# Summing the experts' rows on one Trainium2 core: fold and turn as identity products on TensorE, gate on ScalarE, last token block by halves

## The chip, the cores and the metric

The kernel runs on one core of a Trainium2 chip. The metric is the device time of one execution in microseconds (us), the median of the runs shown. A profile comes from one further execution of the same program; its span runs from the first instruction to the last.

## The reference, cut to what matters

Two transformer blocks over 512 tokens of width 1024, fp32. The first ends in a mixture of 64 experts, of which each token uses 8. What is computed around the change:

```
g = g / sum(g) * 2.5                       # gates of the 8 chosen experts of a token
out = swiglu(t[tok], w1[e], w3[e], w2[e]) * g   # one row per pair of token and expert
routed = segment_sum(out, tok)             # sum of the 8 rows of each token
x = x + gate2 * (routed + shared)          # gate2: one value per column of the model
# then the second block: h @ mla_w_in, ... on x
```

In the kernel the expert rows stand in DRAM (`yrows`, called expert_rows in the profile), eight rows of 1024 values for each token, already gated per pair. `X` holds the result transposed: the partitions are model columns (8 tiles of 128), the free dimension the 512 tokens. The shared expert has been added to X before.

## The kernel before, in words

Each engine has one program, made of stages in the order in which `@stage(...)` appends them. An engine runs its own instructions in order and waits for others by semaphores. Weights come as chunks of 128x1024 through a ring of four buffers; ScalarE rounds each to its high part (`split_act`, L191), VectorE takes the low part (`split_dve`, L196), and every linear layer is three products per tile (L289 to L291). Three chunks are split ahead of their use.

The stage changed here stands between the last expert block and the second transformer block. There are four token blocks (tb) of 128 tokens. For one block the eight rows of a token are 8 x 1024 values in a partition; they are loaded as four transfers n = 4 tb to 4 tb + 3, each of two rows (1 MB, 8 KB contiguous a partition), into `YG`, which has room for eight such transfers. They are issued on the SP queue (L2254 to L2259); transfer n waits until n - 7 have been used (`yg_used`). Behind them on the same queue stand the weight loads of the next layer (L2261 on).

VectorE (L2398 to L2408): the first two transfers are added to `YA` (128x2048), then `back(tb - 1)` brings the block before into X, then the third and fourth transfers are added, and the two halves of YA are folded to `YF` (128x1024), which gives the block to TensorE (`ya_whole`). `back` (L2385) is eight instructions: X = PSUM x gate column + X, each 128x128, in two halves of four model tiles. A `drain` stands before an instruction of VectorE that reads what the one before wrote.

TensorE (L2410 on): eight transposes of 128x128 a block against the identity, four to PSUM bank 2 (half 0) and four to bank 3 (half 1), with a signal `ya_t` after each half; the next block waits for `ya_read`, which `back` gives.

Then ScalarE casts the eight tiles of X to `HTh` (L2450, tiles 0 to 3 after the first half of the last block, 4 to 7 after the second), VectorE takes `HTl` (L2456, behind three small instructions L2436, L2437 on `lamc`), and the layer `mla_in` begins with its products L289, tile by tile as HTl comes.

Of the kernel before, what the change touches and what calls it, by code (L numbers as in the profile page):

```python
# [6 lines left out]
ALU = mybir.AluOpType  # L7
# [6 lines left out]
P = 128  # L14
D = 1024
S = 512
DT = D // P
NB = S // P
# [78 lines left out]
def build(nc, wstream, wada, cvec, consts, cols, rbias, positions, wexp, wrouter, lists, xT, out, first=True, second=True):  # L97
    with ExitStack() as ctx:
        sems = {}

        def sem(name):
            if name not in sems:
                sems[name] = ctx.enter_context(nc.semaphore(name))
            return sems[name]
# [51 lines left out]
        def stage(engine):  # L156
            def add(f):
                programs[engine].append(f)
                return f
            return add  # L160
# [734 lines left out]
        if first:  # L895
# [1340 lines left out]
            def _(sp):  # L2236
# [17 lines left out]
                for n in range(NB * 4):  # L2254
                    if n >= 8:
                        sp.wait_ge(yg_used, n - 7)
                    sp.dma_start(YG[:, n % 8 * 2:n % 8 * 2 + 2, :].rearrange("p k d -> p (k d)"),
                                 yrows.rearrange("(b p k) d -> b p (k d)", p=P, k=8)[n // 4][:, n % 4 * 2 * D:(n % 4 + 1) * 2 * D]
                                 ).then_inc(yg_in[n % 8], 16)  # L2259
# [120 lines left out]
                    split_dve(dve, EXPERT1 + c)  # L2380


            @stage("dve")
            def _(dve):
                def back(tb):  # L2385
                    for half in range(2):
                        dve.wait_ge(sem("ya_t"), 2 * tb + half + 1)
                        for m in range(4):
                            x = X[:, 4 * half + m, tb * P:(tb + 1) * P]
                            last = nc.vector.scalar_tensor_tensor(  # L2390
                                out=x, in0=PS[:, 2 + half, m * P:(m + 1) * P],
                                scalar=cond[:, 40 + 4 * half + m:41 + 4 * half + m], in1=x, op0=ALU.mult, op1=ALU.add)
                        last.then_inc(sem("ya_read"), 1)
                def rows(n):
                    dve.wait_ge(yg_in[n % 8], 16 * (n // 8 + 1))
                    return YG[:, n % 8 * 2:n % 8 * 2 + 2, :].rearrange("p k d -> p (k d)")

                for tb in range(NB):  # L2398
                    ya = YA[:, tb % 2, :]
                    nc.vector.tensor_tensor(ya, rows(4 * tb), rows(4 * tb + 1), ALU.add).then_inc(yg_used, 2)  # L2400
                    if tb:
                        back(tb - 1)
                    for n in (2, 3):
                        dve.drain()
                        nc.vector.tensor_tensor(ya, ya, rows(4 * tb + n), ALU.add).then_inc(yg_used, 1)
                    dve.drain()
                    nc.vector.tensor_tensor(YF[:, tb % 2, :], ya[:, 0:D], ya[:, D:2 * D], ALU.add).then_inc(sem("ya_whole"), 1)
                back(NB - 1)  # L2408

            @stage("pe")  # L2410
            def _(pe):
                for tb in range(NB):
                    pe.wait_ge(sem("ya_whole"), tb + 1)
                    for half in range(2):
                        if tb:
                            pe.wait_ge(sem("ya_read"), 2 * (tb - 1) + half + 1)
                        for m in range(4):
                            mm = nc.tensor.transpose(PS[:, 2 + half, m * P:(m + 1) * P],
                                                     YF[:, tb % 2, (4 * half + m) * P:(4 * half + m + 1) * P], const("ident"))
                        mm.then_inc(sem("ya_t"), 1)  # L2420


# [623 lines left out]
```

## Time and profile before

| what | value |
|---|---|
| median of 3 runs | 2460.19 us (2456.32 to 2464.57) |
| the profiled execution: its own time | 2464.23 us |
| its span | 2462.4 us |
| mean granted TensorE clock | 0.966 |
| TensorE (PE) busy | 2273.2 us, 92% |
| VectorE (DVE) busy | 1580.2 us, 64% |
| ScalarE (ACT) busy | 1197.2 us, 49% |
| transfers YG<-expert_rows | 16 of 1024 KB, median 15.3 us to landing |

PE stands for the matmuls, PEld for weight loads that lie beside them. A clock of 1.00 is 2.4 GHz, of 0.50 it is 1.2 GHz. Times of rows are in us from the start of the span. In a row of the timeline stand start, duration (of the whole run of like instructions where the count is over 1), engine, line, operation and tiles, and in brackets how long the engine had been idle and which instruction ended the wait. SPq is the SP queue's issue of a transfer.

### The profile page before, as it was taken

To read this page: it belongs to the slowest core of one execution; us is meant where nothing else is said; L and a number is where in the kernel's file an instruction comes from. 1 tells how busy PE (TensorE), PEld (TensorE's weight loads), DVE (VectorE), ACT (ScalarE), POOL (GpSimd) and SP (SyncE) were. 2 spreads that over 40 slices of the span, in tenths; PEclk is the share of its full clock that TensorE was granted. 3 is DMA by queue.
4 is the path that set the end of the run, shared out by engine and by line. 5 is a ranking of instruction groups with operands and counts; after the bars stand their busy time and mean duration, and the time that the engine had idled before them with its cause. 6 is when DMAs were issued, how large, how long until landed. Compare 5 with 4: busy or idle time off the path is not lost.

```text
span 2462.4 us, 30817 instructions
## 1 busy us (share of the span) xinstructions
PE 2273.2 (92%) x10172; PEld 1764.7 (72%) x10172; DVE 1580.2 (64%) x2431; ACT 1197.2 (49%) x1766; POOL 236.2 (10%) x355
## 2 busy tenths in 40 slices
PE   6998998899999999983899899999999888999997
PEld 4776675678888888862666688887778556888875
DVE  7789656799999999977665643333452677333335
ACT  4432434488888888872335332333222673232322
POOL 0000000133333333321000000000020000000000
PEclk8999999999999999996899999999999999999999
DMA  8521132699999999986220222323222102322332
GB/s 317 197 95 60 48 133 90 240 356 390 388 375 397 389 385 379 373 312 264 109 77 1 68 94 96 100 94 103 94 77 94 35 10 76 103 94 94 102 103 77
DMA packets 97374, 424.04 MB, mean 172 GB/s; under 512 B 20305, under 2 KB 20561, under 8 KB 70496
## 3 DMA queue, kind: packets, MB, share of 16 engines
q1 hardware_dynamic: 76096, 384.63, 42.3%
q0 software_dynamic: 19648, 34.72, 3.8%
q10 hardware_dynamic: 1504, 3.10, 0.3%
q8 instruction: 69, 1.13, 0.2%
q14 instruction: 57, 0.47, 0.1%
HBM read 421.81 MB, written 39.45 MB: 187 GB/s over the span
## 4 chain that ended last, share of the span: by engine, by line
PE 78%; DVE 11%; issue 4%; ACT 3%; DMA 2%; DVEq 2%; SPq 0%; POOLq 0%; ACTq 0%; POOL 0%
PE PS L289 22%; PE PS L290 22%; PE PS L291 22%; PE PS L642 3%; PE PS L1860 2%; PE PS L664 2%; DVE wl L196 1%; PE PS L653 1%; DVEq L1209 1%; DVE M L1206 1%; DMA ada_wa<-wada 1%; DVE X L568 1%; PE PS L1885 1%; ACT wh L191 1%; DMA YG<-expert_rows 1%
## 5 line engine op out<-in xcount | busy, mean ns | idle before, releaser
L196 DVE TENSOR_TENSOR wl<-raw,wh 128x1024 fp32r<-128x1024 f32 x239 | 292.6, 1225 | 394.4 <-ACT wh L191 388.1
L289 PE MATMUL PS<-HTh,wh 128*128 128x512 f32 x1248 | 505.8, 405 | 34.3 <-DVE HTl L594 19.3
L290 PE MATMUL PS<-HTl,wh 128*128 128x512 f32 x1248 | 492.8, 395 | 0.0
L291 PE MATMUL PS<-HTh,wl 128*128 128x512 f32 x1248 | 492.2, 394 | 0.0
L196 DVE TENSOR_TENSOR wl<-eraw,wh 128x1024 fp32r<-128x1024 f32 x384 | 459.0, 1223 | 21.6 <-ACT wh L191 17.8
L191 ACT ACTIVATE wh<-raw 128x1024 fp32r<-128x1024 f32 x239 | 251.8, 1056 | 395.7 <-PE PS L291 370.7
L191 ACT ACTIVATE wh<-eraw 128x1024 fp32r<-128x1024 f32 x384 | 396.1, 1055 | 17.1 <-PE PS L291 12.7
L289 PEld LDWEIGHTS PS<-HTh,wh 128*128 128x128 f32 x1248 | 238.5, 191 | 101.1 <-issue 35.9
L290 PEld LDWEIGHTS PS<-HTl,wh 128*128 128x128 f32 x1248 | 239.2, 192 | 50.9 <-issue 3.4
L291 PEld LDWEIGHTS PS<-HTh,wl 128*128 128x128 f32 x1248 | 238.4, 191 | 51.2
L289 PE MATMUL PS<-wh,XTh 128*128 128x512 f32 x536 | 224.3, 419 | 5.2 <-DVE wl L2049 2.7
L290 PE MATMUL PS<-wl,XTh 128*128 128x512 f32 x536 | 213.5, 398 | 0.0
L291 PE MATMUL PS<-wh,XTl 128*128 128x512 f32 x536 | 212.9, 397 | 0.0
L289 PE MATMUL PS<-AFh,wh 128*128 128x512 f32 x352 | 141.1, 401 | 0.0
L290 PE MATMUL PS<-AFl,wh 128*128 128x512 f32 x352 | 139.6, 396 | 0.0
L291 PE MATMUL PS<-AFh,wl 128*128 128x512 f32 x352 | 139.5, 396 | 0.0
L289 PEld LDWEIGHTS PS<-wh,XTh 128*128 128x128 f32 x536 | 101.6, 189 | 26.8 <-DVE wl L2049 4.1
L875 ACT ACTIVATE AFh<-AFf 128x512 f32 x44 | 27.8, 632 | 189.6 <-DVEq L885 189.6
L291 PEld LDWEIGHTS PS<-wh,XTl 128*128 128x128 f32 x536 | 101.4, 189 | 24.7
L290 PEld LDWEIGHTS PS<-wl,XTh 128*128 128x128 f32 x536 | 101.8, 190 | 18.5
L289 PE MATMUL PS<-wh,HHh 128*128 128x512 f32 x268 | 106.1, 396 | 3.7 <-DVE HHl L2371 2.8
L290 PE MATMUL PS<-wl,HHh 128*128 128x512 f32 x268 | 106.3, 397 | 0.0
(407 smaller groups left out, 3378.5 us busy)
## 6 DMA issues: line engine op xcount, KB each, us to landing
eraw<-wstream SPq DMA_DIRECT2D x192, 1024.0 KB, 7.6
raw<-wstream SPq DMA_DIRECT2D x240, 512.0 KB, 3.3
YG<-expert_rows SPq DMA_DIRECT2D x16, 1024.0 KB, 15.3
ada_w<-wada SPq DMA_DIRECT2D x28, 512.0 KB, 5.2
eraw<-wexp SPq DMA_DIRECT2D x9, 1024.0 KB, 7.2
ada_wb<-wada SPq DMA_DIRECT2D x2, 2048.0 KB, 15.4
ada_g<-wada SPq DMA_DIRECT2D x2, 2048.0 KB, 10.5
X<-xT SPq DMA_DIRECT2D x4, 512.0 KB, 7.6
```

The lines of the kernel that those rows point to most:

```text
L191: nc.scalar.activation(wh[:, ci % RING, :], src, ACT.Copy).then_inc(split_high, 1)
L196: nc.vector.tensor_tensor(wl[:, ci % RING, :], src, wh[:, ci % RING, :].bitcast(F32), ALU.subtract).then_inc(split_done, 1)
L289: nc.tensor.matmul(o, lh, rh, start=start, stop=False)
L290: nc.tensor.matmul(o, lh, rl, start=False, stop=False)
L291: return nc.tensor.matmul(o, ll, rh, start=False, stop=stop)
L568: nc.vector.tensor_tensor(x(m), x(m), sq[:, 1, :], ALU.subtract).then_inc(cen, 1)
L642: mm = nc.tensor.matmul(PS[:, sbank(u, m), 0:P * (j + 1)], q[:, j * P:(j + 1) * P], k[:, 0:P * (j + 1)], start=x == 0, stop=x == len(prods ...
L653: mm = nc.tensor.transpose(PS[:, 4 + u % 2, kb * P:(kb + 1) * P], E_[:, u % 3, 0, kb * P:(kb + 1) * P], const("ident"))
L664: mm = nc.tensor.matmul(o, values(h, kb), Pt[:, u % 2, kb * P:(kb + 1) * P], start=kb == 0, stop=kb == j)
L875: nc.scalar.activation(ah(n, i), a_[:, n % 2, :], ACT.Copy).then_inc(s_h, 1)
L1206: nc.vector.max(M8[:], acc)
L1860: mm = nc.tensor.transpose(PS[:, 2 + m // 4, (m % 4) * P:(m % 4) * P + P], XG[:, n % 4, m * P:(m + 1) * P], const("ident"))
```

## The change

In blocks 0 to 2 VectorE no longer folds: it gives the whole of YA (128x2048) to TensorE after a drain, and TensorE makes for each 128 columns of the result two accumulating products, YA part 0 and YA part 1 against the identity, which fold and turn at once. ScalarE (a new stage, put ahead of its casts L2450) multiplies each 128x128 of PSUM by its gate column into `YB`; VectorE's `back` becomes one add of 4 x 128 columns per half, from YB into X. Block 3 is loaded by halves of the columns: n = 12 and 13 bring columns 0 to 511 of the eight rows, n = 14 and 15 columns 512 to 1023, in pieces of 2 KB; the last comes as two parts, the second waiting until ten transfers have been used, into the semaphore of buffer 0. VectorE sums and folds each half by itself to YF, and TensorE transposes each half as before. Semaphore `ya_scaled` is counted on the shared `norm_scaled`.

```diff
@@ sp @@
                     if n >= 8:
                         sp.wait_ge(yg_used, n - 7)
+                    if n >= NB * 4 - 4:
+                        half, k0 = n % 4 // 2, n % 2 * 4
+                        src = yrows.rearrange("(b p k) d -> b p k d", p=P, k=8)[NB - 1]
+                        for a, g in ((0, 4),) if n < NB * 4 - 1 else ((0, 2), (2, 2)):
+                            if a:
+                                sp.wait_ge(yg_used, 10)
+                            sp.dma_start(YG[:, n % 8 * 2:n % 8 * 2 + 2, :].rearrange("p k (j d) -> p (k j) d", j=2)[:, a:a + g, :],
+                                         src[:, k0 + a:k0 + a + g, half * 512:half * 512 + 512]
+                                         ).then_inc(yg_in[n % 8 if a == 0 else 0], 16)
+                        continue
@@ act, dve @@
+            YB = place("YB", [P, 2, 2, 512], 5120)
+            ya_scaled, ys0 = tally("norm_scaled", 2 * NB)
+            @stage("act")
+            def _(act):
+                for tb in range(NB):
+                    for half in range(2):
+                        act.wait_ge(sem("ya_t"), 2 * tb + half + 1)
+                        if tb >= 2:
+                            act.wait_ge(sem("ya_read"), 2 * (tb - 2) + half + 1)
+                        for m in range(4):
+                            op = nc.scalar.activation(YB[:, tb % 2, half, m * P:(m + 1) * P], PS[:, 2 + half, m * P:(m + 1) * P],
+                                                      ACT.Copy, scale=cond[:, 40 + 4 * half + m:41 + 4 * half + m])
+                        op.then_inc(ya_scaled, 1)
-                def back(tb):
-                    for half in range(2):
-                        dve.wait_ge(sem("ya_t"), 2 * tb + half + 1)
-                        for m in range(4):
-                            x = X[:, 4 * half + m, tb * P:(tb + 1) * P]
-                            last = nc.vector.scalar_tensor_tensor(
-                                out=x, in0=PS[:, 2 + half, m * P:(m + 1) * P],
-                                scalar=cond[:, 40 + 4 * half + m:41 + 4 * half + m], in1=x, op0=ALU.mult, op1=ALU.add)
-                        last.then_inc(sem("ya_read"), 1)
+                def back(tb, halves=(0, 1)):
+                    for half in halves:
+                        dve.wait_ge(ya_scaled, ys0 + 2 * tb + half + 1)
+                        x = X[:, 4 * half:4 * half + 4, tb * P:(tb + 1) * P]
+                        nc.vector.tensor_tensor(x, x, YB[:, tb % 2, half, :].rearrange("p (m t) -> p m t", m=4),
+                                                ALU.add).then_inc(sem("ya_read"), 1)
-                for tb in range(NB):
+                for tb in range(NB - 1):
                     ya = YA[:, tb % 2, :]
+                    if tb == 2:
+                        dve.wait_ge(sem("ya_t"), 2)
                     nc.vector.tensor_tensor(ya, rows(4 * tb), rows(4 * tb + 1), ALU.add).then_inc(yg_used, 2)
                     if tb:
                         back(tb - 1)
                     for n in (2, 3):
                         dve.drain()
-                        nc.vector.tensor_tensor(ya, ya, rows(4 * tb + n), ALU.add).then_inc(yg_used, 1)
+                        op = nc.vector.tensor_tensor(ya, ya, rows(4 * tb + n), ALU.add)
+                        op.then_inc(yg_used, 1)
+                    dve.drain().then_inc(sem("ya_whole"), 1)
+
+                dve.wait_ge(sem("ya_t"), 4)
+                for half in range(2):
+                    ya = YA[:, 1, half * D:half * D + D]
+                    a, b = (rows(4 * (NB - 1) + 2 * half + x) for x in range(2))
+                    nc.vector.tensor_tensor(ya, a[:, 0:D], a[:, D:2 * D], ALU.add)
+                    back(*((NB - 2,) if half == 0 else (NB - 1, (0,))))
                     dve.drain()
-                    nc.vector.tensor_tensor(YF[:, tb % 2, :], ya[:, 0:D], ya[:, D:2 * D], ALU.add).then_inc(sem("ya_whole"), 1)
-                back(NB - 1)
+                    nc.vector.tensor_tensor(ya, ya, b[:, 0:D], ALU.add)
+                    dve.drain()
+                    if half:
+                        dve.wait_ge(yg_in[0], 48)
+                    nc.vector.tensor_tensor(ya, ya, b[:, D:2 * D], ALU.add)
+                    dve.drain()
+                    nc.vector.tensor_tensor(YF[:, 0, half * 512:half * 512 + 512], ya[:, 0:512], ya[:, 512:D],
+                                            ALU.add).then_inc(sem("ya_whole"), 1)
+                back(NB - 1, (1,))
@@ pe @@
                 for tb in range(NB):
-                    pe.wait_ge(sem("ya_whole"), tb + 1)
                     for half in range(2):
+                        pe.wait_ge(sem("ya_whole"), tb + 1 + (half if tb == NB - 1 else 0))
                         if tb:
-                            pe.wait_ge(sem("ya_read"), 2 * (tb - 1) + half + 1)
+                            pe.wait_ge(ya_scaled, ys0 + 2 * (tb - 1) + half + 1)
                         for m in range(4):
-                            mm = nc.tensor.transpose(PS[:, 2 + half, m * P:(m + 1) * P],
-                                                     YF[:, tb % 2, (4 * half + m) * P:(4 * half + m + 1) * P], const("ident"))
+                            o, at = PS[:, 2 + half, m * P:(m + 1) * P], (4 * half + m) * P
+                            if tb < NB - 1:
+                                for k in range(2):
+                                    mm = nc.tensor.matmul(o, YA[:, tb % 2, k * D + at:k * D + at + P], const("ident"),
+                                                          start=k == 0, stop=k == 1)
+                            else:
+                                mm = nc.tensor.transpose(o, YF[:, 0, at:at + P], const("ident"))
                         mm.then_inc(sem("ya_t"), 1)
```

## Rows read from the trace of the kernel before

**Rows 1.** Windows: stretch, us, busy by engine, PEclk, DMA share, GB/s

```profile
1149.00:1159.00 10.00, 0.77 (x4) 0.37 (x2) 9.51 (x12) 0.00 (x0) 0.00 (x0) 0.50 1.01 421
1159.00:1170.00 11.00, 1.97 (x8) 1.57 (x8) 10.72 (x14) 0.00 (x0) 0.00 (x0) 0.50 1.01 422
...
1185.30:1197.00 11.70, 11.70 (x45) 9.54 (x46) 5.19 (x8) 3.05 (x6) 0.00 (x0) 0.86 0.14 46
```

**Rows 2.** Timeline, VectorE and TensorE, one token block

```profile
1144.13 2.29 DVE L2405 TENSOR_TENSOR YA<-YA,YG 128x2048 f32<-128x2048 f32 x1 [0.21 <-DMA YG<-expert_rows]
...
1147.80 1.97 PE L2418 MATMUL PS<-K,YF 128*128 128x128 f32 x8 [21.99 <-DVE YF L2407]
1149.22 2.29 DVE L2400 TENSOR_TENSOR YA<-YG 128x2048 f32<-128x2048 f32 x1 [1.47 <-DMA YG<-expert_rows]
...
1158.44 1.23 DVE L2407 TENSOR_TENSOR YF<-YA 128x1024 f32<-128x1024 f32 x1
1159.58 2.29 DVE L2400 TENSOR_TENSOR YA<-YG 128x2048 f32<-128x2048 f32 x1
```

**Rows 3.** Tile YG, transfers n = 12 and 13, then n = 15

```profile
L2257 SPq DMA_DIRECT2D YG<-expert_rows x2: 320/376/431, 1151.5 to 1151.9; - x2
DMA to landing us min/median/max: 15.0/16.1/17.1
...
L2257 SPq DMA_DIRECT2D YG<-expert_rows x1: 319/319/319, 1158.4 to 1158.4; - x1
DMA to landing us min/median/max: 15.7/15.7/15.7
```

**Rows 4.** Timeline, the end of the last block

```profile
1177.15 2.29 DVE L2405 TENSOR_TENSOR YA<-YA,YG 128x2048 f32<-128x2048 f32 x1 [0.47 <-issue]
...
1181.97 2.16 DVE L2390 SCALAR_TENSOR_TENSOR X<-PS,cond,X 128x128 f32<-128x128 f32 x8 [1.21 <-PE PS L2418]
...
1185.29 0.77 PE L289 MATMUL PS<-HTh,wh 128*128 128x512 f32 x1 [0.29 <-DVE HTl L2456]
```

**Rows 5.** TensorE: turns of the stage, value products (L664), transposes (L653) of attention

```profile
L2418 PE MATMUL PS<-K,YF 128*128 128x128 f32 x32 | 7.9, 428 | 49.1 <-DVE YF L2407 49.1
...
L664 PE MATMUL PS<-Ptb,VM x160: 275/275/582, 1286.1 to 1353.4; 128*128 128x128 f32 x160
...
1949.87 0.66 PE L653 MATMUL PS<-K,Ed 128*128 128x128 f32 x4
...
1952.15 1.16 PE L664 MATMUL PS<-Ptd,VD 128*128 128x128 f32 x8
```

**Rows 6.** Windows after pauses, and the first products after one

```profile
39.00:45.00 6.00, 5.98 (x14) 4.80 (x15) 6.00 (x10) 3.08 (x5) 0.00 (x0) 0.50 1.02 405
45.00:50.00 5.00, 5.00 (x23) 4.05 (x23) 4.79 (x6) 2.21 (x3) 0.00 (x0) 0.98 0.37 135
...
1185.30:1188.50 3.20, 3.20 (x8) 2.52 (x9) 3.20 (x6) 3.05 (x6) 0.00 (x0) 0.50 0.02 5
...
1280.17 0.71 PE L642 MATMUL PS<-KN,QN 128*128 128x128 f32 x4 [2.15 <-ACT VM L809]
...
1280.50:1284.00 3.50, 3.50 (x14) 2.33 (x14) 0.96 (x6) 0.88 (x4) 0.00 (x0) 0.54 0.00 0
...
1287.00:1290.50 3.50, 3.50 (x8) 1.19 (x7) 0.00 (x0) 0.19 (x1) 0.00 (x0) 0.50 0.00 0
```

**Rows 7.** ScalarE and VectorE, instructions like the added ones

```profile
1305.07 0.26 ACT L753 ACTIVATE Ptb<-PS 128x128 f32<-128x128 f32 x1
1305.25 0.28 ACT L760 ACTIVATE HTh<-PS 128x128 fp32r<-128x128 f32 x1
...
L990 ACT ACTIVATE HTh<-HF,cond 128x512 fp32r<-128x512 f32 x8 | 5.8, 721 | 4.8 <-DVE HF L1026 4.8
...
L2450 ACT ACTIVATE HTh<-X 128x512 fp32r<-128x512 f32 x8 | 4.3, 615 | 51.5 <-DVE X L2390 51.5
...
L2456 DVE TENSOR_TENSOR HTl<-X,HTh 128x512 fp32r<-128x512 f32 x8 | 4.9, 687 | 0.1
```

## The prediction, made before the changed kernel ran

> **What bounds the kernel now.** Read first the windows of the stretch between the experts and the next layer [rows 1]. From 1139 to 1185 us TensorE does nearly nothing: in 1149 to 1170 us the 16 DMA engines are full (share 1.01, 421 and 422 GB/s) and VectorE is busy 9.51 of 10 us and 10.72 of 11. So two things run side by side at almost the same pace, and TensorE and the later layers wait for both. The granted clock of TensorE is 0.50, its 1.2 GHz level, until the next layer.
>
> Then the order of one token block [rows 2]. VectorE adds row pairs (2.29 us each), gates and adds the turned block before (eight instructions, 2.16 [rows 4]), adds two more pairs and folds (1.23). From the pair add at 1149.22 to that at 1159.58 is 10.36 us, and the next period is the same; four transfers of 1 MB at 421 GB/s are 9.96 us. The pair transfers, issued at 1151.5 and 1151.9 us with 15.0 and 17.1 us to landing, are there at 1166.5 and 1169.0, and the last at 1158.4 + 15.7 = 1174.1 [rows 3]. VectorE reaches the last block's first add at 1159.58 + 10.36 = 1169.94, 0.9 us after its data; the fourth add starts at 1177.15, 3 us behind the last landing. The transfers set the pace of blocks 0 and 1; by the last block VectorE does. The end is a chain [rows 4]: last add ends at 1179.44, fold, eight turns (1.97 [rows 2]), eight gate-and-adds (2.16), then casts, and the first product of the next layer at 1185.29. All later time hangs on that start, since TensorE is busy 11.70 of 11.70 us from there [rows 1].
>
> **What is removed.** In blocks 0 to 2: VectorE's fold (1.22, about 1.2 with its drain), and its gating of a block falls from 2.16 to two adds of 4 x 128 columns. The nearest row for one is 128x512 fp32 at 0.687 us, about 0.61 back to back [rows 7], so 1.3. VectorE's own work for a block falls to 3 x 2.29 + 1.3 + some 0.3 of drains = 8.5 us, under the 9.96 us of the transfers. If nothing else mattered VectorE would wait for DMA.
>
> **What is added on TensorE.** Each of blocks 0 to 2 now takes 16 true fp32 products of 128x128 instead of 8 transposes. A transpose is one instruction: 8 in 1.97 us [rows 2], one of them 0.428 [rows 5], so (1.97 - 0.43)/7 = 0.22 us apart at 1.2 GHz. A true fp32 product is two instructions: the value products of the second layer's attention are 8 heads x (1+2+3+4) tiles = 80 products and stand as x160 [rows 5]; eight of these instructions take 1.16 us, so (1.16 - 0.275)/7 = 0.126 apart at 2.4 GHz; four transposes take 0.66, (0.66 - 0.275)/3 = 0.128, so an instruction of either kind costs the same. I take 0.22 for one at the low clock, as for a transpose, and half of that and a little, 0.115, at the high one. A block is then 32 instructions: all slow 31 x 0.22 + 0.43 = 7.25 us, all fast 31 x 0.115 + 0.27 = 3.84 us.
>
> Which clock? Rises seen: TensorE begins at 39.02 after a pause, and the clock is 0.50 over 39 to 45 us and 0.98 after; it begins at 1185.29 and is 0.50 until 1188.5, 0.97 or more after: 6.0 and 3.2 us of work [rows 6]. At the start of attention the clock falls (0.54 from 1280.50 on) after a pause of 2.15 us, and with fp32 products busy 3.50 of 3.50 us it is still 0.50 in 1287 to 1290.5, seven to ten us later [rows 6]. Each burst here follows some 6 us of idleness, so I let every burst start slow. A rise at 4.9 us into it gives 22 slow and 10 fast: 22 x 0.22 + 10 x 0.115 + 0.2 = 6.2; none gives 7.25. I take B = 6.5.
>
> The Trainium skill (TensorE: Matmul & The Clock Gate, Terms, entry "xbus") says that transpose mode is four times faster for fp32. By that a product would cost four transposes, 16 x 4 x 0.22 = 14.1 us a block. The trace does not agree: warm, four transposes take 0.66 and eight product instructions (four products) 1.16 [rows 5], under twice.
>
> **What is added on ScalarE.** Four gatings of 128x128 from PSUM per half. Copies of that shape take 0.26 to 0.28 us, 0.18 apart [rows 7]. A per-partition operand from SBUF makes 128x512 take 722 ns instead of 615 [rows 7], 0.1 more. So 3 x 0.28 + 0.36 = 1.2 us a half; bounds 3 x 0.18 + 0.27 = 0.8, and 1.5 with 0.36 each. ScalarE has nothing else here, but its later casts for the next layer are queued behind the last half's gating.
>
> **The new wait.** VectorE now gives a block to TensorE, does one pair add (2.29 us), and then waits in order for both halves, turned and gated, before the other adds. Behind that wait stand the two adds that free buffers and give the next block. Before, the cover was 2.29 us against about 1.1 of transposes per half. Now half 0 is there 0.1 + 3.7 + 1.3 = 5.1 us after the block is given, half 1 after 0.06 + B + 0.07 + 1.2 = 7.8. One period, block to block: 7.8 + 0.05 + 0.69 (last add) + 0.1 + 2.29 + 0.1 + 2.29 + 0.1 = 13.4 us. That is above the DMA's 9.96 and above today's 10.36: this is the new bound.
>
> **The sum.** Block 0 is given at 1144.13 + 2.29 + 0.1 = 1146.5 (the add at 1144.13, the block's last, had waited 0.21 for its transfer [rows 2]). Block 1 at 1159.9, block 2 at 1173.4; DMA has landed everything that these need (1154.1, 1164, by the 2.5 us spacing back from [rows 3]).
> Last block, first half: the wait for block 2's second half ends at 1173.4 + 7.8; its add gives 1181.9. Two 1024-wide adds (1.22 each, the fold's row), a 512-wide fold (0.69), three drains: 3.4, so 1185.3. The first 1024-wide add lies under the wait. Second half: it waits for four transposes (3 x 0.22 + 0.43 = 1.09), gate 1.2, add 0.69 and 0.2 of signals, 3.15 together (its own first add, 1.22, lies under that): 1188.5; again 3.4: 1191.9; again 3.15: 1195.0. From the last add to the first product of the next layer are 1185.29 - 1184.13 = 1.16 us [rows 4]: 1196.2. That is 10.9 us later than 1185.29.
> The early half of X gains nothing: ScalarE casts it only after the last gating.
> **Transfers.** Four loads of 1 MB now come in 2 KB pieces, the last in two parts; no row shows 2 KB pieces in a long queue. From the landing before them (1166.5 - 2.5 = 1164.0) they may take 10 us as now or, at half the rate, 20 and end at 1184. Either costs 0: the first half (1169.0, or 1174) is touched at 1173.5 under a wait that lasts to 1181, and the last part is needed at about 1190. The SP queue's new wait, for ten used buffers, ends at 1159.9 + 2.3 = 1162.2, when transfers up to 1171.5 are queued; the three weight loads behind it are wanted from the next layer's first chunks on. Without that cover each us of delay would be a us.
>
> The profiled execution took 2464.23 us, with a span of 2462.4; with the change 2475.1. That execution is 4.0 above the median 2460.19 of the three runs (2456.32 to 2464.57). I set the change on the median: 2460.2 + 10.9 = **2471**.
>
> **Bounds.** Low: B = 5.5 (rise after 3.3 us) and ScalarE 0.85 a half. B counts three times (two periods and the last wait), ScalarE five times: 10.9 - 3.0 - 1.8 = +6. High: B = 7.25 and ScalarE 1.5: 10.9 + 2.3 + 1.5 = +14.7, and the next layer's start may find its clock later than the 3.2 us of this execution, up to 6.0: half of 2.8 lost, +16. So 2466 to 2476 for this case.
>
> **Rivals.**
> A, not slower: *short bursts.* The clock stays at its high level from burst to burst, B = 3.84, and ScalarE is at its low bound 0.85. A period is then 5.6 + 4.9 = 10.5 (B + 0.85 + 0.87 for signals and one add, then two adds and drains); block 2 is given at 1167.5, and the last block's steps end at 1173.1, 1176.5, 1178.9, 1182.3, 1184.6, the product at 1185.8: +0.5, with up to 1.6 back if the next layer starts fast. 2459 to 2461. It decides at a period of 10.4 us. For it: TensorE's busy time here rises threefold. Against: gaps of 6 us between bursts, and a fall after a pause of 2.15 us [rows 6]. The same time, +1.4 for slow transposes at the end, comes out if a product is one instruction; the x160 row is against that. 11% together.
> B, faster: *the transfers set the pace, as VectorE's own 8.5 us would allow.* It needs B and gating under 4.3 us together, so a high clock and one-instruction products. From the last landing: add 1.3, fold 0.7, turn 1.15, gate 1.25, add 0.75, and 1.16: 1174.1 + 6.3 = 1180.4, -5 us, 2455. 2%.
> C, *a product takes four times a transpose*: slow bursts of 64 x 0.22 = 14.1 instead of 6.5 us, three times 7.6 more, 10.9 + 22.8 = +34: 2494. The two rows of [rows 5] are against it. It is the rule of the page named above. 2%.
> D, *narrow pieces*: under 162 GB/s (4.19 MB from 1164 to 1190) the transfers end the stage; at 140 GB/s they end at 1194, the product is at 1200.3, +15: 2475. 1%.
>
> **Numbers.** The forecast has 84%. A change under 0.3% (7.4 us) can't be told from none here. The forecast's centre is +10.9 with low end +6, and medians of three move by some 2 us: 0.73 slower beyond that bound, 0.11 within. A gives 0.09 within and 0.02 faster, B 0.01 and 0.01, C and D 0.03 slower; one more hundredth goes to faster for what I have not seen. Slower 0.76, same 0.20, faster 0.04. The range takes the forecast's own with its upper end and reaches towards A: 2462 to 2477.
>
> **What would show it.** In the profile after: VectorE idle before its X adds, released by ScalarE's gating, for some 2 us in block 1 (its pair add starts late, by DMA), 4.7 in block 2 and 6 in the last; 32 product instructions a block at 0.22 us apart, PEclk 0.50 at least through the first half; block 2 given near 1173; DMA share under 1 before 1180; the next layer's first product near 1196. Wrong if a period is under 11 us, if TensorE shows 16 instructions a block, or if VectorE waits for DMA instead.

## The result, and the profile after

The changed kernel takes 2468.92 us (median of 20 runs, 2465.03 to 2478.28), the kernel before 2459.99 (20 runs, 2455.43 to 2466.81): a ratio of 1.0035 [1.0026, 1.0044], 8.9 us slower. The profiled execution has a span of 2470.1 us against 2462.4. The forecast was 2471.

The stage is measured below from the issue of its first transfer to the first product of the next layer. Before, that is 1131.69 to 1185.29, 53.60 us; after, 1131.63 to 1195.79, 64.16 us: 10.6 us more, where 10.9 were forecast.

The page of the kernel after, busy time of the engines in the whole span: TensorE has 8.9 us more, ScalarE 9.3 more, VectorE 5.8 less. None of the three differences is the time lost. TensorE's 8.9 equals the difference of the medians by chance: e3 below has 8.5 more than the kernel before (2281.7 us busy), and takes as long as it.

```profile
PE 2282.1 (92%) x10244; PEld 1777.4 (72%) x10244; DVE 1574.4 (64%) x2408; ACT 1206.5 (49%) x1798; POOL 236.9 (10%) x355
```

The windows of the stage after (columns as in [rows 1]):

```profile
1149.00:1159.00 10.00, 3.86 (x22) 3.67 (x21) 7.73 (x5) 2.29 (x8) 0.00 (x0) 0.67 1.01 417
1159.00:1170.00 11.00, 6.65 (x32) 6.46 (x32) 5.93 (x5) 2.29 (x8) 0.00 (x0) 0.66 1.02 396
1170.00:1180.00 10.00, 6.76 (x32) 6.57 (x32) 4.78 (x4) 1.29 (x5) 0.00 (x0) 0.54 0.81 312
1180.00:1190.00 10.00, 1.12 (x4) 0.72 (x4) 7.32 (x8) 2.14 (x8) 0.00 (x0) 0.63 0.00 0
```

In the windows of [rows 1] VectorE was busy 10.72 of 11 us. It is now busy 5.93 of 11, and 4.78 of 10 in the next window. The transfers still fill their engines up to 1170, and are over by 1180. In 1170 to 1180 no engine is full: that is what a chain of handovers looks like. The timeline names the chain (the second and third block, then the last):

```profile
1146.42 6.44 PE L2462 MATMUL PS<-K,YA 128*128 128x128 f32 x32 [20.36 <-DVEq L2432]
...
1152.90 1.14 ACT L2404 ACTIVATE YB<-PS,cond 128x128 f32<-128x128 f32 x4 [1.51 <-PE PS L2462]
1154.07 0.69 DVE L2414 TENSOR_TENSOR X<-X,YB 128x512 f32<-128x512 f32 x1 [1.96 <-ACT YB L2404]
1154.86 4.68 DVE L2430 TENSOR_TENSOR YA<-YA,YG 128x2048 f32<-128x2048 f32 x2
...
1159.63 6.65 PE L2462 MATMUL PS<-K,YA 128*128 128x128 f32 x32 [6.78 <-DVEq L2432]
1160.40 2.29 DVE L2425 TENSOR_TENSOR YA<-YG 128x2048 f32<-128x2048 f32 x1 [0.87 <-DMA YG<-expert_rows]
...
1164.63 0.69 DVE L2414 TENSOR_TENSOR X<-X,YB 128x512 f32<-128x512 f32 x1 [1.93 <-ACT YB L2404]
...
1167.49 0.69 DVE L2414 TENSOR_TENSOR X<-X,YB 128x512 f32<-128x512 f32 x1 [2.17 <-ACT YB L2404]
1168.28 4.67 DVE L2430 TENSOR_TENSOR YA<-YA,YG 128x2048 f32<-128x2048 f32 x2
...
1173.05 6.76 PE L2462 MATMUL PS<-K,YA 128*128 128x128 f32 x32 [6.77 <-DVEq L2432]
1173.19 1.23 DVE L2438 TENSOR_TENSOR YA<-YG 128x1024 f32<-128x1024 f32 x1 [0.23 <-issue]
...
1178.05 0.69 DVE L2414 TENSOR_TENSOR X<-X,YB 128x512 f32<-128x512 f32 x1 [3.64 <-ACT YB L2404]
...
1181.03 0.69 DVE L2414 TENSOR_TENSOR X<-X,YB 128x512 f32<-128x512 f32 x1 [2.29 <-ACT YB L2404]
...
1191.62 1.11 PE L2465 MATMUL PS<-K,YF 128*128 128x128 f32 x4 [5.34 <-DVE YF L2447]
...
1195.79 0.77 PE L289 MATMUL PS<-HTh,wh 128*128 128x512 f32 x1 [0.28 <-DVE HTl L2502]
```

Read one block as a loop. A burst of 32 starts at 1146.42, ScalarE's last four gatings end at 1154.04, VectorE's held add at 1154.76, its two pair adds at 1159.54, and the next burst starts at 1159.63. Each link begins within 0.1 us of the end of the one before. The period is 13.21 us, then 13.42; before it was 10.36 [rows 2]. Where a bracket in VectorE's rows names the DMA (0.87 at 1160.40), the transfer was late, but that add lies beside the burst, and VectorE then idles 1.93 us anyway. The view of waits sums the new idle time of VectorE:

```profile
DVE X L2414 <- ACT YB L2404: 15.6, 7, 3.6
```

That is us in total, times, and the longest. It stands on VectorE's row, but ScalarE takes only 1.14 us of each wait. In the first five the rest is the burst, in the last two (1.25 and 2.38 us) it is four transposes.

### The profile page after: what moved, and what is told of

The parts are those of the page before. It is cut to its first block, busy times and chain, and to the rows that moved or that the text cites. A ratio compares the mean times of both kernels' runs of the same rounds, so it can differ in the third digit from the quotient of the medians.

```text
span 2470.1 us, 30983 instructions
## 1 busy us (share of the span) xinstructions
PE 2282.1 (92%) x10244; PEld 1777.4 (72%) x10244; DVE 1574.4 (64%) x2408; ACT 1206.5 (49%) x1798; POOL 236.9 (10%) x355
## 4 chain that ended last, share of the span: by engine, by line
PE 78%; DVE 10%; issue 4%; ACT 3%; DVEq 2%; DMA 1%; SPq 0%; ACTq 0%; POOL 0%; POOLq 0%
PE PS L289 22%; PE PS L290 22%; PE PS L291 22%; PE PS L642 2%; PE PS L1860 2%; PE PS L664 2%; DVE wl L196 1%; DVEq L1209 1%; PE PS L2462 1%; PE PS L653 1%; DVE M L1206 1%; DMA ada_wa<-wada 1%; ACT wh L191 1%; DVE X L568 1%; PE PS L1885 1%
```

## The experiments

Theory: the loop just read sets the time, that is the burst at TensorE's low clock, then the gating, then an add that stands in VectorE's order ahead of the adds which give the next block. Rivals: the transfers, now in narrow pieces, set the pace; or the halves of the last block cost the time; or the products are dear at any clock. Unless said otherwise, the edits below are edits of the kernel after, and each verdict stands against runs of the kernel before on the same chip (2459.82 us in 34 runs beside the first four, 2461.0 in 22 beside the next four, 2460.05 in 29 beside the last three). The stage lengths are each from one profiled execution.

| kernel | fold | gate | gated add | last block | stage, us | median, us | ratio to before |
|---|---|---|---|---|---|---|---|
| before | VectorE | VectorE | early | whole | 53.60 | 2459.99 | |
| after | products | ScalarE | early | halves | 64.16 | 2468.92 | 1.0035 [1.0026, 1.0044] |
| e1 | VectorE | ScalarE | early | halves | 55.35 | 2463.86 | 1.0010 [0.9997, 1.0022] |
| e2 | products | VectorE | early | halves | 59.06 | 2467.70 | 1.0030 [1.0016, 1.0043] |
| e3 | products | ScalarE | late | halves | 52.28 | 2460.15 | 0.9995 [0.9985, 1.0006] |
| e4 | VectorE | VectorE | early | halves | 54.51 | 2462.05 | 1.0009 [0.9998, 1.0019] |
| e6 | products | ScalarE | early | whole | 64.27 | 2474.01 | 1.0049 [1.0032, 1.0066] |
| e8 | products | ScalarE | late, own waits | halves | 50.84 | 2455.98 | 0.9983 [0.9973, 0.9992] |
| e9 | VectorE | ScalarE | late | whole | 51.30 | 2456.56 | 0.9982 [0.9970, 0.9994] |
| e12 | VectorE | ScalarE | late, own waits | halves | 50.35 | 2456.28 | 0.9986 [0.9973, 0.9998] |
| e10 | before, with 12 tiny products a block | | | | 54.15 | 2460.65 | 1.0000 [0.9991, 1.0009] |
| e11 | after, TensorE kept busy | | | | 55.40 | 2463.09 | 1.0009 [0.9996, 1.0022] |
| e5 | as e11, too much filler | | | | 82.54 | 2490.07 | 1.0124 [1.0106, 1.0141] |

**e1, the products undone.** VectorE folds again, TensorE transposes; gate and halves stay.

```diff
-                    dve.drain().then_inc(sem("ya_whole"), 1)
+                    nc.vector.tensor_tensor(YF[:, 0, :], ya[:, 0:D], ya[:, D:2 * D], ALU.add).then_inc(sem("ya_whole"), 1)
...
-                                for k in range(2):
-                                    mm = nc.tensor.matmul(o, YA[...], const("ident"), start=k == 0, stop=k == 1)
+                            mm = nc.tensor.transpose(o, YF[:, 0, at:at + P], const("ident"))
```

> Edit: the changed kernel with the products undone: VectorE folds blocks 0 to 2 again (1.22 us) and TensorE turns them with 8 transposes; the gate stays on ScalarE, the last block stays by halves. Theory (the 32-instruction burst ahead of an in-order wait is what costs): the burst falls from 6.5 to 2.0 us, block 2 is given near 1169.0 instead of 1173.05, the first product of the next layer stands near 1187.1 instead of 1195.8: 8 to 9 us faster than the changed kernel, about 2 slower than before, 2460 to 2463. Rival (the gate on ScalarE and the halved last block cost the most): little changes, 2467 to 2470.

The stage takes 55.35 us, 8.8 less than after. Halves and narrow pieces are all there, and yet of the 10.6 us that the stage had lost 1.8 are left, and of the 8.9 us in the medians 4.0. Neither of them is the main cause.

**e2, the gate back on VectorE**, products and halves kept.

```diff
-                        nc.vector.tensor_tensor(x, x, YB[...], ALU.add).then_inc(sem("ya_read"), 1)
+                        for m in range(4):
+                            last = nc.vector.scalar_tensor_tensor(out=x, in0=PS[...], scalar=cond[...], in1=x, op0=ALU.mult, op1=ALU.add)
+                        last.then_inc(sem("ya_read"), 1)
```

> Edit: the changed kernel with only the gate put back on VectorE (eight gate-and-adds of 128x128 from PSUM); products and halves stay. Theory: in each of five waits (two bursts before block 2 is given, the burst of block 2, and two halves at the end) 1.14 us of gating plus a 0.69 add becomes 1.08 of gate-and-add, so some 0.8 us each: first product near 1191.7, 4 us faster than the changed kernel, 6 slower than before, 2465 to 2467. Rival (VectorE's own work is the bound): slower than the changed kernel, by 0.8 us a block, 2471 to 2473.

The stage takes 59.06 us, 5.1 less than after: the handover through ScalarE (1.14 and an add of 0.69, against gate-and-adds of 1.12 a half) is the smaller part. The profiled bursts were also shorter than after's (5.80, 6.62 and 5.47 us), so the 5.1 is not the gate's alone. The medians differ by only 1.2 us and the two ratios overlap: what the gate costs rests on the stage of one profile.

**e3, only the order changed.** Products, gate and halves stay; `back(tb - 1)` stands behind the giving of block tb.

```diff
                     nc.vector.tensor_tensor(ya, rows(4 * tb), rows(4 * tb + 1), ALU.add).then_inc(yg_used, 2)
-                    if tb:
-                        back(tb - 1)
...
                     dve.drain().then_inc(sem("ya_whole"), 1)
+                    if tb:
+                        back(tb - 1)
...
-                    back(*((NB - 2,) if half == 0 else (NB - 1, (0,))))
...
-                back(NB - 1, (1,))
+                back(NB - 2)
+                back(NB - 1)
```

> Edit: the changed kernel, all parts kept, but the adds of the block before into X stand behind the give of the next block, not behind its first pair add, so that a product burst and its gating lie under a whole block of adds. Theory: no wait for ScalarE before the give; VectorE's 8.5 us per block are under the transfers' 10, block 2 is given near 1166.5, the last half near 1177, first product near 1181.3: 14 us faster than the changed kernel, 4 faster than before, 2455 to 2458. Rival (TensorE or the transfers in 2 KB pieces are behind the loss): block 2 is given near 1173 all the same, 2466 to 2470.

In the last block too the gated adds now stand behind both halves' folds. 11.9 us of the stage are gone: block 2 is given 35.8 us after the first issue instead of 41.4, which is 5.6 of them, and the other 6.3 are gained in the last block. The timeline of e3:

```profile
1143.82 5.25 PE L2462 MATMUL PS<-K,YA 128*128 128x128 f32 x32 [20.44 <-DVEq L2430]
...
1153.79 5.38 PE L2462 MATMUL PS<-K,YA 128*128 128x128 f32 x32 [4.72 <-DVEq L2430]
1153.83 1.29 DVE L2414 TENSOR_TENSOR X<-X,YB 128x512 f32<-128x512 f32 x2
...
1157.76 2.29 DVE L2425 TENSOR_TENSOR YA<-YG 128x2048 f32<-128x2048 f32 x1 [2.64 <-DMA YG<-expert_rows]
...
1165.06 6.51 PE L2462 MATMUL PS<-K,YA 128*128 128x128 f32 x32 [5.90 <-DVEq L2430]
1165.10 1.29 DVE L2414 TENSOR_TENSOR X<-X,YB 128x512 f32<-128x512 f32 x2
...
1168.19 1.23 DVE L2438 TENSOR_TENSOR YA<-YG 128x1024 f32<-128x1024 f32 x1 [1.80 <-DMA YG<-expert_rows]
```

The two gated adds run right behind each give with no wait for ScalarE, and VectorE now idles for the DMA (2.64 and 1.80 us). So the wait's place in the order was the necessary part of the theory. The bursts are still mostly slow, though shorter than after's 6.44 to 6.76 (5.25, 5.38 and 6.51 us). They don't decide here: even 6.76 and the last gating's 1.14 us would end within the 9.97 us between the first two gives. The expectation was 49.6 us and 52.28 came. Block 2 was given 1.0 us later than expected (35.8 us after the first issue, not 34.8), behind transfers that landed late (below); the other 1.7 us came in the last block, which waited 1.80 us for its transfers.

**e4, halves alone** on the kernel before: the new loads and the last block by halves, fold and gate on VectorE.

```diff
-                for tb in range(NB):
+                for tb in range(NB - 1):
...
+                for half in range(2):
+                    nc.vector.tensor_tensor(ya, a[:, 0:D], a[:, D:2 * D], ALU.add)
+                    back(*((NB - 2,) if half == 0 else (NB - 1, (0,))))
```

> Edit: only the halved last block is kept; fold and gate on VectorE, transposes in all blocks, as before. Theory: VectorE is the bound in the last block, so earlier data help nothing and the extra steps of the second half cost a little: first product at 1185.5 to 1186, within 1 us of before, 2459 to 2462. Rival (the halves alone bring a gain, 2 us or more, as half of the turn and gate lies under adds): first product at 1183 or earlier.

0.9 us longer in the stage than before; the ratio can't be told from 1.

**e5 and e11, TensorE kept busy between the bursts** with products of constants into an unused PSUM bank, whose results nobody reads. e5 has 46 ahead of the first burst, 11, 12 and 8 behind the bursts and 8 between the halves; e11 has 22, then 7, 7 and 5, and 5.

```diff
+                def fill(n):
+                    for _ in range(n):
+                        nc.tensor.matmul(PS[:, 5, :], const("ones"), const("mla_cos"), start=True, stop=True)
```

> Edit: the changed kernel with fp32 products of constants (ones by a 512-wide constant) into a free PSUM bank as filler in TensorE's gaps: 46 before the first burst, 11, 12 and 8 after the bursts, 8 between the halves of the last block. Their results are used by nothing. They hold the clock at its 2.4 GHz level. Theory (the burst's length ahead of the in-order wait): the burst falls from 6.4 to 6.8 us to about 3.9, the period from 13.3 to 10.7, block 2 is given 21.4 us after block 0 instead of 26.6, the stage from the first transfer's issue to the next layer's first product takes about 55 us instead of 64.2: 8 to 10 us faster than the changed kernel, 0 to 2 slower than before, 2459 to 2462. Rival (the gating and signals, not the clock, make the wait): gain under 3 us, 2466 or more. Filler that runs over into a burst would show as a burst that starts late.

Each filler was two instructions of 0.43 us, not one; the first 92 took 39.75 us, and the first burst began only at 1159.19. The time of e5 says nothing about the wait. Its bursts took 3.73 us. With half the filler:

> Edit: as the filler kernel before it, whose filler ran 39.75 us instead of some 20 and held the first burst up by 19 us; now half of it: 22 fillers before the first burst, 7, 7 and 5 after the bursts, 5 between the halves (0.86 us each at the high clock). Theory: bursts of 3.8 us that start with the give, stage of 54 to 56 us against 64.2 of the changed kernel: 2459 to 2462, the same as before. Rival: the wait stays as long, 2467 or more.

Timeline of e11, then its windows:

```profile
1145.50 3.84 PE L2469 MATMUL PS<-K,YA 128*128 128x128 f32 x32 [1.23 <-DVEq L2432]
...
1156.57 3.84 PE L2469 MATMUL PS<-K,YA 128*128 128x128 f32 x32 [1.22 <-DVEq L2432]
...
1167.18 3.84 PE L2469 MATMUL PS<-K,YA 128*128 128x128 f32 x32 [0.76 <-DVEq L2432]
```

```profile
1150.00:1160.00 10.00, 8.78 (x43) 5.51 (x42) 8.12 (x6) 1.66 (x7) 0.00 (x0) 1.00 1.01 421
1160.00:1170.00 10.00, 9.24 (x43) 5.53 (x42) 7.56 (x6) 1.88 (x7) 0.00 (x0) 1.00 1.02 390
```

The clock is 1.00 throughout, the same 32 instructions take 3.84 us instead of 6.44 to 6.76, the periods are 11.07 and 10.61, and the stage takes 55.40 us, 8.8 less than after (the last block's transposes are faster too, 0.66 us a half instead of 1.11). So the products are not dear whatever the clock: at the high one they cost no more than e1's transposes at the low one. Rival A of the prediction was sound as a mechanism; what it lacked was its condition. Its period was put at 10.5, its stage at +0.5 us; e11 has 11.07 and 10.61, and +1.8.

**e6, the last block whole again**, with products too and with full-width loads.

```diff
-                for tb in range(NB - 1):
+                for tb in range(NB):
```

> Edit: the changed kernel with the last block whole as the others: four transfers in 8 KB pieces, 16 products, gate on ScalarE. Theory: the halves neither gained nor lost much; the last block then has a full wait of 8 us for block 2 and a full turn and gate at its end: first product within 1 us of the changed kernel's, 2467 to 2470. Rival (the halves and their 2 KB pieces cost): 2 us or more faster, because the transfers land 2 us earlier; rival (the halves gain): 2 us or more slower.

Stage 64.27 against 64.16. The halves, meant to shorten the end, bring and cost nothing here. The median of four runs is above what was expected, 5 us above after's. Each against the kernel before beside it, that is 13.0 us to 8.9, with intervals that overlap; no part of the stage explains it, and I leave it open. So that the halves cost nothing rests on the stages alone. In its profile 2.3 of 3.7 us of span stand in the second layer's attention (see the rows of L653 below).

**e8, e3 with each add of the last block waiting for its own transfer alone.**

```diff
-                    a, b = (rows(4 * (NB - 1) + 2 * half + x) for x in range(2))
+                    a = rows(4 * (NB - 1) + 2 * half)
                     nc.vector.tensor_tensor(ya, a[:, 0:D], a[:, D:2 * D], ALU.add)
                     dve.drain()
+                    b = rows(4 * (NB - 1) + 2 * half + 1)
```

> Edit: the kernel with the late adds into X, and in the last block each add waits for its own transfer only, where both transfers of a half were waited for ahead of its first add. Theory: VectorE stood idle 1.80 us there for a transfer that only the second add needs; the stage shortens by 1.0 to 1.3 us, to about 51.2 us from the first transfer's issue to the next layer's first product (52.3 with the late adds alone, 53.6 before). Time 2457 to 2460, ratio to before 0.9985 to 0.9995. Rival (the last transfers bound it): no change against the late adds alone.

**e9, the late gated add and ScalarE's gate alone**: VectorE folds, TensorE transposes, the last block is whole.

```diff
-                    if tb:
-                        back(tb - 1)
...
                     nc.vector.tensor_tensor(YF[:, 0, :], ya[:, 0:D], ya[:, D:2 * D], ALU.add).then_inc(sem("ya_whole"), 1)
+                    if tb:
+                        back(tb - 1)
```

> Edit: of the change only the gate on ScalarE is kept, with the late adds into X; VectorE folds, TensorE turns by 8 transposes in every block, the last block is whole, transfers in 8 KB pieces. Theory: VectorE's work for a block is 9.8 us, just under the transfers' 10; block 3's last add follows the last landing at once (42.4 us after the first issue), and the stage takes about 51.2 us, 2.4 less than before: 2456 to 2459, ratio about 0.999. Rival (a halved last block is needed for the gain): stage 53 or more. Also: with only transposes on TensorE the ninth transfer lands 24.9 us after the first issue, as before, and not 26.2 as in both kernels with products; if it lands at 26.2 here too, the products are not what delays it.

**e12, e8 without the products**: VectorE folds, TensorE transposes.

```diff
-                                    mm = nc.tensor.matmul(o, YA[...], const("ident"), start=k == 0, stop=k == 1)
+                            mm = nc.tensor.transpose(o, YF[:, 0, at:at + P], const("ident"))
```

> Edit: late adds into X, gate on ScalarE, fold and transposes in all blocks (no products), last block by halves with each add waiting for its own transfer. Theory: no instruction fetch in the stretch (ninth transfer at 24.9), last transfer at 43.1 in its 2 KB pieces, the last fold at 46.4, stage about 50.6 us: within 1 us of the two kernels with late adds (50.8 and 51.3), 2455 to 2458. Rival (halves and whole differ by more once no wait is left): stage under 50 or over 52.

All three are faster than the kernel before, by 0.14 to 0.18%, and can't be told apart. (Of the medians expected above, those of e9, e10, e12 came inside their ranges, e4 on the edge of its own; e1 came 0.9 us above, e2 0.7, e3 2.2, e11 1.1 and e6 4.0, and e8 1.0 below; e5 was far off.) e9's timeline shows why:

```profile
1153.28 1.28 DVE L2404 TENSOR_TENSOR X<-X,YB 128x512 f32<-128x512 f32 x2
1153.41 1.97 PE L2436 MATMUL PS<-K,YF 128*128 128x128 f32 x8 [8.02 <-DVE YF L2421]
1154.83 2.29 DVE L2413 TENSOR_TENSOR YA<-YG 128x2048 f32<-128x2048 f32 x1 [0.27 <-DMA YG<-expert_rows]
...
1163.25 1.29 DVE L2404 TENSOR_TENSOR X<-X,YB 128x512 f32<-128x512 f32 x2
1163.39 1.97 PE L2436 MATMUL PS<-K,YF 128*128 128x128 f32 x8 [8.01 <-DVE YF L2421]
1164.81 2.29 DVE L2413 TENSOR_TENSOR YA<-YG 128x2048 f32<-128x2048 f32 x1 [0.27 <-DMA YG<-expert_rows]
```

From 1154.83 to 1164.81 are 9.98 us, the transfers' own 9.96: with 0.87 us of VectorE freed a block by the gate (2.16 less 1.29) and nothing waited for, the DMA sets the pace again, and the products would free VectorE where it is not needed. The stage is 2.3 us shorter than before (51.30) and the medians 4.4. No run has the late order with the gate left on VectorE. By an estimate from [rows 2] and [rows 4] it would bring little in blocks 0 to 2, as VectorE's own work for a block (3 x 2.29 + 2.16 + 1.22 and drains) would still be some 10.4 us.

**e10, one suspected side effect alone.** The kernel before with 12 products of 2 columns behind the transposes of blocks 0 to 2; they take no part in the result, they only lengthen TensorE's program.

```diff
+                    if tb < 3:
+                        for _ in range(12):
+                            nc.tensor.matmul(PS[:, 5, 0:2], const("ones"), const("ident")[:, 0:2], start=True, stop=True)
```

> Edit: the kernel before, with 12 tiny fp32 products (two columns, constants into a free PSUM bank, results unused) after the turns of each of the first three token blocks: as many TensorE instructions more as the change has, but no data of the stage, no ScalarE work, no narrow transfers. Theory (TensorE's longer program fetches a block of instructions in this stretch, on one of the 16 DMA engines, and every later transfer lands by that engine): the page shows a packet of the instruction queue between 1145 and 1162 us, and the ninth transfer lands 26.1 us after the first issue instead of 24.9, all later ones also 1.2 to 1.3 late; the time about 1 us above before, since VectorE follows the transfers by under 1 us, 2460 to 2463. Rival (the products' reads or the clock slow the transfers): landings as before, 24.9.

The question was why the transfers landed later in after, and not in e1 or e4. The rows of tile YG for the transfer n = 8 (issue, duration, then time to landing), of the kernel before and of after:

```profile
L2257 SPq DMA_DIRECT2D YG<-expert_rows x1: 320/320/320, 1141.6 to 1141.6; - x1
DMA to landing us min/median/max: 15.0/15.0/15.0
```

```profile
L2267 SPq DMA_DIRECT2D YG<-expert_rows x1: 320/320/320, 1141.5 to 1141.5; - x1
DMA to landing us min/median/max: 16.3/16.3/16.3
```

From the first issue n = 8 lands 24.9 us later before, 26.2 after, and each one behind it is late by the same 1.2 to 1.3 us. The view of the DMA queues of after, 1155 to 1156 (packets, MB, share of 16 engines):

```profile
q8 instruction: 1, 0.02, 6.7%
```

A piece of an engine's own instructions is fetched through one packet; 6.7% of 16 engines in 1 us is 1.07 us of one engine, which the full queue pays. The packet stands in this part of the stage in after, e2, e3, e6, e8 and e10, and there the landings slip; it does not in the kernel before, e1, e4, e9 and e12, and there none slips. In e10 it comes in 1155 to 1156, n = 8 is still on time (24.8) and n = 9 lands at 28.3 instead of 27.2 to 27.4; in e11 it comes at 1171 to 1172, and the landings slip there: 40.5, then 43.2 where e1 has 40.4 and 41.7. The place of the slip follows the packet. (In e10 it was one transfer later than I had expected, and 0.9 us, not 1.2 to 1.3.)

## Why the prediction was right, point by point

**The chain.** The gives were forecast at 1146.5, 1159.9 and 1173.4 and came at 1146.42, 1159.63 and 1173.05. The last block's steps were put at 1181.9, 1185.3, 1188.5, 1191.9 and 1195.0; they ended at 1181.72, 1185.10, 1188.18, 1191.56 and 1194.63. The next layer's first product was put at 1196.2 and came at 1195.79. e3 shows that it was this chain: with the gated adds moved behind the gives, and nothing else, the time is given back.

**The burst.** B was 6.5; the three took 6.44, 6.65 and 6.76. Here are windows through them:

```profile
1146.40:1149.50 3.10, 3.08 (x14) 3.08 (x15) 0.40 (x1) 0.00 (x0) 0.00 (x0) 0.50 1.00 415
1149.50:1151.40 1.90, 1.90 (x11) 1.90 (x10) 1.89 (x1) 1.14 (x4) 0.00 (x0) 0.50 1.04 431
1151.40:1152.90 1.50, 1.46 (x11) 1.27 (x9) 0.69 (x1) 0.00 (x1) 0.00 (x0) 0.83 0.99 410
...
1156.00:1159.60 3.60, 0.00 (x0) 0.00 (x0) 3.44 (x2) 0.00 (x0) 0.00 (x0) 0.50 1.03 423
1159.60:1164.00 4.40, 4.37 (x20) 4.37 (x21) 2.29 (x1) 0.55 (x3) 0.00 (x0) 0.50 0.99 403
1164.00:1166.30 2.30, 2.28 (x14) 2.09 (x12) 0.69 (x1) 0.60 (x3) 0.00 (x0) 0.66 1.03 385
```

The granted clock is 0.50, the 1.2 GHz level, for the first 5 us of the first burst, rises behind that, and has fallen back before the next burst. The prediction set the rise at 4.9 us, with 22 slow instructions and 10 fast; the first burst has 26 slow (0.21 us apart, a little faster than my 0.22) and then 6 fast ones. So more of them were slow, each a little quicker than set, and the sum is off by 0.06 to 0.26 us. The third burst has 0.54 over its whole length. High clock gives 3.84 us a burst, the number worked out from [rows 5] and measured in e11. So a true fp32 product was two instructions, as the x160 row said: 16 products stand as x32. Rival C is refuted by the same rows. That 6.5 came so close is in part luck. The same 32 instructions took 5.25 to 6.79 us in e2, e3, e6 and e8, all after pauses of 4.5 us or more, and the shortest lies below the prediction's low bound of 5.5; no run shows what sets the moment of the rise.

**The gate.** 1.2 us a half was forecast, 1.14 measured for its four instructions (the row at 1152.90).

**The idle time of VectorE.** Forecast some 2 us in block 1, 4.7 in block 2 and 6 in the last; the rows say 1.96, then 1.93 + 2.17 = 4.10, then 3.64 + 2.29 = 5.93. Block 2's is 0.6 less, as its pair add started 0.87 us late by DMA, in the same gap.

**The transfers: a step that missed, under a cover that held.** They were said to land as in the kernel before up to n = 11 (1164.0), which was 1165.3. The instruction packet had not been thought of. The Trainium skill (Runtime: NRT & Kernel Launch, Instruction fetch mechanics) says that an engine's sequencer fetches its program by DMA in blocks while it runs, and that this is "mostly hidden". The trace of after agrees for the engine that runs the instructions: its burst behind the packet began 0.09 us after VectorE's last add. e10 shows what the packet costs the neighbour: 0.9 us for every transfer behind it in a full queue (1.2 to 1.3 in after).

The 2 KB pieces were bounded between the present rate and half of it. They were measured at 2.7 us a MB instead of 2.5: landings 32.3, 35.0, 37.7, 40.4 us after the first issue in e1, 385 to 388 GB/s, against 2.5 us and 421 GB/s [rows 1] for wide ones. The Trainium skill (DMA: Bandwidth & Descriptors, Specifications) puts the line rate at pieces of 512 B or more. These are 2 KB, and this case has 8% less than for the wide ones of the same tile; the measurement decides.

Either delay costs nothing in after, as forecast, since the first half was there at 1151.8 + 18.9 = 1170.7 and is first touched at 1173.19. Once the order is mended the cover is gone, and the same delays stand in the time: e3 waits 2.64 and 1.80 us for the DMA, part of which is the ordinary pace.

**The stage against the median.** The stage grew by 10.6 us, the profiled span by 7.7, the medians by 8.9 (6.4 to 10.8 by the interval). The missing 2.8 us of the profiled execution lie behind the stage. The transposes of attention in the two executions, of the kernel before and then of after:

```profile
L653 PE MATMUL PS<-K,Eb x80: 272/273/473, 1284.7 to 1351.6; 128*128 128x128 f32 x80
```

```profile
L653 PE MATMUL PS<-K,Eb x80: 272/273/354, 1295.2 to 1359.7; 128*128 128x128 f32 x80
```

From first to last are 66.9 us before and 64.5 after. In the former the granted clock is 0.54 over 1280 to 1290, in the latter it is 0.83 at its lowest, over 1290 to 1300. It isn't the change: e1, e3, e6 and e11 have 66.7 to 66.9, and e2, e4, e9 and e10 have 64.5 to 64.6, across all the parts (e8 and e12 lie between, at 66.0 and 66.1). A stage is therefore better compared by its own two marks than by the spans. The prediction put its sum on the median of before and not on the profiled execution; that was the right choice by 4 us, and the 2 us that it ended too high are within what medians and this draw of the clock move. In the other kernels, too, the difference of the medians from before and that of the stages don't agree: the former is 1.2 to 2.4 us higher in e1, e2, e3, e4, e6 and e11, and 0.5 to 2.3 lower in e8, e9 and e12. No run shows why, so what a part is worth is known to some 2 us.

**What the parts were worth.** In the stage: without the products -8.8 us, at a high clock -8.8, without ScalarE's gate -5.1, in the late order -11.9, without halves +0.1. These sum to far more than 10.6, because each shortens the same loop, and from a period of about 10 us on the transfers hold it: they are not terms of a sum. What the products save VectorE (the prediction's 8.5 us of own work a block) is real but unusable here: rival B would need it, and the DMA's 9.96 stands ahead of it.

## What to carry to other kernels

Work taken from a full engine to an idle one is not free if the full one waits for it in order: count the round trip, and put the instruction that collects the result behind the one that hands over the next piece; here that place alone was worth 11.9 us of the stage, and the three kernels that came out faster than the original (e8, e9, e12) all have it. After a pause of 4.5 us or more TensorE began each burst at its low clock (5.3 to 6.8 us for a burst that takes 3.84 at the high one), so price short bursts by rows taken just after a pause. Compare a stage by marks at its two ends, since the clock in a later stage moved the span of single executions by 2.4 us.

## What was not expected of the hardware

- One packet of 0.02 MB that fetches instructions delayed every later landing of the full transfer queue by about 1 us (0.9 to 1.3), and a longer program on TensorE moves it: 24 instructions more in each of three blocks (e10) brought it from behind the transfers into their midst.
- Transfers in 2 KB pieces take 2.7 us a MB where wide ones take 2.5, and their issue holds the SP queue: the issue of n = 14 took 4.99 us in after (8.29 in e3), that of a wide one 0.32 to 0.60. In e5, where the transfers ahead of it had landed, it took 0.36.
- A 128x512 filler product of fp32 constants was two instructions of 0.43 us each at the high clock, 0.86 us for one product, as the 128x128 ones are two of 0.11.
